# A two-layer hybrid encoder on one core: the four position-table writes stand ahead of the first-matrix loops of the first MLP

## The chip, the cores and the metric

One core of a Trainium2 chip runs the whole program, in one launch. The metric is the device time of an execution in microseconds (us). The kernel before took 2384.89 us, the median of 3 runs (2376.09 to 2386.47).

## The reference, cut to what matters

The trunk has two layers over 256 tokens of width 2048, in float32. Layer 0 mixes by dilated attention and a state-space scan side by side, layer 1 by a two-dimensional neighbourhood attention with a learned bias per head. A squared-ReLU MLP with hidden width 8192 follows each of them.

```python
def squared_relu_mlp(xn, w1, w2):
    hdn = jnp.square(jax.nn.relu(xn @ w1))
    return hdn @ w2

for i in range(DEPTH):                       # DEPTH = 2
    hn = rmsnorm(x, norm_mix[i])
    mix = mixer_ab(hn, ...) if i % 2 == 0 else mixer_c(hn, c_w_qkv[j], c_w_out[j], c_rpb[j])
    x = x + mix
    hn = rmsnorm(x, norm_mlp[i])
    x = x + squared_relu_mlp(hn, mlp_w1[i], mlp_w2[i])
return rmsnorm(x, norm_final)
```

In the neighbourhood attention the bias of a score depends on the head and on the row and column offset of key and query: `rpb[h, row_off + 7, clip(col_off + 15, 0, 30)]`.

## The kernel before, in words

Activations stay in SBUF, and the weights stream through it once, as 744 sub-blocks. The unit of the stream is a sub-block: 4 tiles of 128 rows by 256 columns, 512 KB. Four sub-blocks make a block of 256 output columns, and a block is 32 pairs of matmuls: each weight is split into a high and a low part, and line 1505 multiplies the high part by both parts of the activations (512 columns), line 1506 the low part by their high part (256 columns).

Four buffers each of `raw` and `whl` hold the stream. For sub-block n:

- **SyncE's queue** (`block.sync`, lines 285 to 455) waits until the low part of sub-block n-4 has been made (`lo_done`), and loads it into `raw` (line 449 for the output projection and the MLPs, line 439 for the projection of layer 1).
- **ScalarE** copies `raw` into the high part of `whl` (`high`, line 599) once the load has landed and TensorE is through with sub-block n-4.
- **VectorE** subtracts and so makes the low part (`low`, line 1007; its instructions are recorded at line 916).
- **TensorE** multiplies (`sub_mm`, line 1482) after `lo_done`.

Each engine runs its program in order. ScalarE and VectorE follow the same order for a block (`block_step`, lines 611 and 1061): sub-block 3 of this block, sub-blocks 0 to 2 of the next block, and then the results of this block: ScalarE takes the halves out of PSUM (`take_halves`, line 610), VectorE adds them (`ysum`) and, in a block of a first matrix, makes the squared ReLU and its two parts in `hid` (`squared_relu`, line 1034), in a block of a second matrix or of an output projection adds to `x` (`residual`, line 1022).

An MLP runs in four quarters. In each a loop of 8 blocks over the first matrix (`w1`) fills `hid`, and a loop of 8 blocks over the second matrix (`w2`) reads it. `mlp_stream` (line 272) lists these loops as 16 blocks per quarter, the first matrix at an offset of 0 and the second at 8. The output projection of layer 0 (`J_OUT0`, 8 blocks) stands ahead of the first MLP (`J_MLP0`, 64 blocks), the projection of layer 1 (`J_QKV1`) behind it.

Where the MLP begins, `x` has to be whole: after the last `x` of the output projection ScalarE makes the high parts of the normed activations (`act`, line 622, 16 tiles) and VectorE their low parts (line 1079, recorded at L919). TensorE's first matmul of the MLP waits for them.

The bias of layer 1 is read with a skew from a table in DRAM, `rpb_pad`, 64 rows of 16 x 889 numbers. `store_rpb(piece)` (line 371) writes 16 of these rows from the tile `rpbw` in one DMA of 889 KB. Ahead of piece 0 it waits for `rpb_zero` (GpSimd's clearing of `rpbw`, line 557), loads the table's 14 KB into `rpbw`, and waits for that load. SyncE's queue waits for all four writes (`rpb_out`) at line 428, ahead of the projection of layer 1. The streaming loop, with the place from which `store_rpb` is called:

```python
if J_MLP0 <= j0 < J_QKV1 and (j0 - J_MLP0) % 16 == 8:
    store_rpb((j0 - J_MLP0) // 16)
with sp.Fori(0, n // 2) as i:
    for p in range(8):
        sp.wait_ge(lo_done, i * 8 + (4 * j0 + p - 3))
        s = p % 4
        src = wk[:, SUBK * s:SUBK * (s + 1), bass.ds(i * (2 * BLK) + p // 4 * BLK, BLK)]
        sp.dma_start(raw[:, s], src).then_inc(raw_in[s], 16)
```

Of the kernel before, what the change touches and what calls it, by code (L numbers as in the profile page):

```python
# [58 lines left out]
J_MLP0 = J_OUT0 + 8  # L59
J_QKV1 = J_MLP0 + 64  # L60
# [35 lines left out]
def build(nc, ins, out):  # L96
# [7 lines left out]
    with ctx:  # L104
# [181 lines left out]
        def _(sp):  # L286
            def load_bias_c(h, b):
                for r in range(ROWS):
                    skew = bass.AP(tensor=rpb_dram.tensor, offset=(3 - r) * RPB_PAD + GRID_W - 1,
                                   ap=[[7 * RPB_PAD, HC], [HC * 7 * RPB_PAD - 1, GRID_W], [RPB_PAD, ROWS], [1, GRID_W]])  # L290
                    src = skew[bass.ds(h, 1)].rearrange("o p r c -> (o p) r c")
                    dst = bias_c[GRID_W * (r % 2):GRID_W * (r % 2 + 1), b, r // 2, :]
                    sp.dma_start(dst.rearrange("p (r c) -> p r c", r=ROWS), src).then_inc(bias_in[b], 16)
# [77 lines left out]
            def store_rpb(piece):  # L371
                rows = slice(GRID_W // 4 * piece, GRID_W // 4 * (piece + 1))
                if piece == 0:
                    sp.wait_ge(rpb_zero, 1)
                    sp.dma_start(rpbw[:, :, 48:48 + RPB_COLS], ins["c_rpb"][0, :, 4:11, :]).then_inc(rpb_in, 16)
                    sp.wait_ge(rpb_in, 16)
                sp.dma_start(rpb_dram[rows].rearrange("r h n -> h r n"), rpbw[:].rearrange("h r n -> h (r n)").unsqueeze(1)
                             .to_broadcast([HC, GRID_W // 4, 7 * RPB_PAD])).then_inc(rpb_out, 16)
# [46 lines left out]
            for j0, n, w in STREAM:  # L425
                wk = w.rearrange("(k p) n -> p k n", p=P)
                if j0 == J_QKV1:
                    sp.wait_ge(rpb_out, 16 * 4)
                    with sp.Fori(0, n // 6) as i:
                        for p in range(24):  # L430
                            block, s = p // 4, p % 4
                            if p % 12 == 8:
                                sp.wait_ge(sc_sum, i * 4 + (HA + p // 12 * 2))
                                for b in range(2):
                                    load_bias_c(i * 4 + (p // 12 * 2 + b), b)
                            sp.wait_ge(lo_done, i * 24 + (4 * j0 + p - 3))
                            src = wk[:, SUBK * s:SUBK * (s + 1),
                                     bass.ds(i * (2 * BLK) + (block % 3 * D + block // 3 * BLK), BLK)]
                            sp.dma_start(raw[:, s], src).then_inc(raw_in[s], 16)
                    continue  # L440
                if J_MLP0 <= j0 < J_QKV1 and (j0 - J_MLP0) % 16 == 8:
                    store_rpb((j0 - J_MLP0) // 16)
                with sp.Fori(0, n // 2) as i:
                    for p in range(8):
# [5 lines that stand above are left out]
# [1473 lines left out]
```

## Time and profile before

| | before |
|---|---|
| median of 3 runs | 2384.89 us (2376.09 to 2386.47) |
| the profiled execution | 2384.85 us, its span 2383.1 us |
| TensorE matmul busy | 2261.5 us (95%) |
| VectorE busy | 1634.6 us (69%) |
| ScalarE busy | 1036.7 us (44%) |
| DMA | 418.47 MB, mean 176 GB/s |
| table writes, at us of the span | first 602.5, last 1142.9 |

All times of rows are us from the start of the span. The profile names one line where a helper records an instruction, so the low parts of weights, the sums and the residual all stand at L916 and are told apart by their tiles. In a row of a timeline the bracket at the end gives the idle time of the engine ahead of the instruction and what ended it.

### The profile page before, as it was taken

How to read it: one execution, taken by the hardware profiler on the slowest of the kernel's cores; microseconds unless marked ns; L12 is line 12 of the kernel's file. 1: busy time of each engine (PE TensorE's matmuls, PEld its weight loads, DVE VectorE, ACT ScalarE, POOL GpSimd, SP SyncE). 2: the span in 40 equal slices, each digit the busy share in tenths (PEclk: the TensorE clock that was granted, in tenths of full speed). 3: DMA queues.
4: the chain of work that ended last, by engine and by line, in shares of the span. 5: the costliest groups of instructions: out<-in, count | busy, mean ns of one | idle time of the engine just before them, and what ended most of it. 6: DMA issues, size and time to landing. Idle time of an engine off the chain costs nothing.

```text
span 2383.1 us, 40168 instructions
## 1 busy us (share of the span) xinstructions
PE 2261.5 (95%) x13779; PEld 1965.2 (82%) x13779; DVE 1634.6 (69%) x2617; ACT 1036.7 (44%) x1457; POOL 285.2 (12%) x201
## 2 busy tenths in 40 slices
PE   6887696999999999999999999999999999999997
PEld 5776576888888888888888888888888888888886
DVE  7999638767656656656658777766765765765765
ACT  6542124454444444444445444445444444444442
POOL 3560013230000000000131000022000000000023
PEclk9999798999999999999999999999999999999999
DMA  7533543556755755755755665655565566565663
GB/s 199 159 117 123 116 136 111 157 161 199 196 186 186 204 180 185 209 185 177 209 185 162 188 188 173 189 174 163 190 201 185 185 194 185 191 194 180 197 189 115
DMA packets 439240, 418.47 MB, mean 176 GB/s; under 512 B 49664, under 2 KB 434896, under 8 KB 438640
## 3 DMA queue, kind: packets, MB, share of 16 engines
q1 hardware_dynamic: 435952, 414.30, 57.6%
q10 hardware_dynamic: 3200, 3.03, 0.4%
q8 instruction: 52, 0.85, 0.1%
q14 instruction: 36, 0.29, 0.0%
HBM read 406.87 MB, written 10.39 MB: 175 GB/s over the span
## 4 chain that ended last, share of the span: by engine, by line
PE 84%; DVE 12%; ACT 1%; issue 1%; DMA 1%; POOL 0%; SPq 0%; DVEq 0%; ACTq 0%
PE psum L1505 53%; PE psum L1506 27%; DVE whl L916 5%; DVE ysum L916 3%; DVE wv L916 1%; PE psum L1691 1%; PE psum L1672 1%; PE psum L1669 1%; DVE wst L916 1%; DMA raw<-in_mlp_w 0%; ACT whl L599 0%; DVE tmpd L916 0%; DMA xin<-in_x 0%; PE psum L1711 0%; DVE ss_a L1237 0%
## 5 line engine op out<-in xcount | busy, mean ns | idle before, releaser
L916 DVE TENSOR_TENSOR whl<-raw,whl 128x1024 fp32r<-128x1024 f32 x744 | 964.7, 1309 | 503.3 <-ACT whl L599 501.4
L599 ACT ACTIVATE whl<-raw 128x1024 fp32r<-128x1024 f32 x744 | 788.2, 1061 | 854.7 <-PE psum L1506 740.1
L1505 PE MATMUL psum<-act,whl 128*128 128x512 f32 x3072 | 1096.5, 401 | 43.8 <-DVE whl L916 32.7
L1506 PE MATMUL psum<-act,whl 128*128 128x256 f32 x3072 | 863.1, 281 | 0.0
L1505 PEld LDWEIGHTS psum<-act,whl 128*128 128x128 f32 x3072 | 583.8, 190 | 187.7 <-DVE whl L916 33.3
L1505 PE MATMUL psum<-hid,whl 128*128 128x512 f32 x2048 | 717.3, 396 | 1.1 <-DVE whl L916 1.1
L1506 PEld LDWEIGHTS psum<-act,whl 128*128 128x128 f32 x3072 | 585.8, 191 | 0.1
L1506 PE MATMUL psum<-hid,whl 128*128 128x256 f32 x2048 | 571.3, 279 | 0.0
L1505 PEld LDWEIGHTS psum<-hid,whl 128*128 128x128 f32 x2048 | 384.4, 188 | 93.9 <-DVE whl L916 1.4
L1506 PEld LDWEIGHTS psum<-hid,whl 128*128 128x128 f32 x2048 | 385.7, 188 | 0.0
L610 ACT ACTIVATE half<-psum 128x256 f32<-128x256 f32 x376 | 123.8, 381 | 345.6 <-PE psum L1506 344.8
L916 DVE TENSOR_TENSOR ysum<-psum,half 128x256 f32<-128x256 f32 x344 | 129.9, 419 | 163.6 <-ACT half L610 163.5
L481 POOL TENSOR_TENSOR ssum<-x 128x256 f32<-128x256 f32 x4 | 2.9, 727 | 1319.1 <-DVE x L916 1319.1
L1505 PE MATMUL psum<-whl,act 128*128 128x512 f32 x384 | 138.7, 403 | 6.6 <-DVE whl L916 6.6
L1506 PE MATMUL psum<-whl,act 128*128 128x256 f32 x384 | 108.2, 282 | 0.0
L1505 PEld LDWEIGHTS psum<-whl,act 128*128 128x128 f32 x384 | 72.7, 189 | 25.6 <-DVE whl L916 5.0
L1505 PE MATMUL psum<-o_c,whl 128*128 128x512 f32 x256 | 90.7, 399 | 0.3 <-DVE o_c L916 0.3
L484 POOL TENSOR_TENSOR sq<-x 128x256 f32<-128x256 f32 x60 | 61.7, 1028 | 187.6 <-DVE x L916 183.0
L1506 PEld LDWEIGHTS psum<-whl,act 128*128 128x128 f32 x384 | 73.1, 190 | 0.0
L1506 PE MATMUL psum<-o_c,whl 128*128 128x256 f32 x256 | 71.8, 281 | 0.0
L486 POOL TENSOR_TENSOR ssum<-ssum,sq 128x256 f32<-128x256 f32 x60 | 69.1, 1152 | 4.7
L916 DVE TENSOR_TENSOR x<-x,ysum 128x256 f32 (+1 forms) x160 | 60.1, 418 | 0.0
(195 smaller groups left out, 1529.4 us busy)
## 6 DMA issues: line engine op xcount, KB each, us to landing
raw<-in_mlp_w SPq DMA_DIRECT2D x512, 512.0 KB, 4.0
raw<-in_c_w_qkv SPq DMA_DIRECT2D x96, 512.0 KB, 4.6
raw<-in_ab_w_in SPq DMA_DIRECT2D x64, 512.0 KB, 4.1
raw<-in_ab_w_out SPq DMA_DIRECT2D x32, 512.0 KB, 4.3
raw<-in_c_w_out SPq DMA_DIRECT2D x32, 512.0 KB, 4.4
raw<-in_s_w_glu SPq DMA_DIRECT2D x8, 512.0 KB, 3.9
bias_c<-rpb_pad SPq DMA_DIRECT2D x64, 64.0 KB, 2.4
rpb_pad<-rpbw SPq DMA_DIRECT2D x4, 889.0 KB, 10.6
```

The costliest lines, as they stand in the source:

```text
L481: nc.gpsimd.tensor_tensor(ssum[:], x[:, 0], x[:, 0], ALU.mult).then_inc(ssum_done, 1)
L484: nc.gpsimd.tensor_tensor(sq[:], x[:, kt], x[:, kt], ALU.mult).then_inc(sq_done, 1)
L486: nc.gpsimd.tensor_tensor(ssum[:], ssum[:], sq[:], ALU.add).then_inc(ssum_done, 1)
L599: nc.scalar.activation(whl[:, s, :, 0, :], raw[:, s], ACT.Copy).then_inc(hi_done, 1)
L610: nc.scalar.activation(half[:, n], psum[:, banks + n, T:2 * T], ACT.Copy).then_inc(half_done, 1)
L916: return nc.vector.tensor_tensor(dst, s0, s1, op)
L1505: pe.matmul(bank, *big, start=first, stop=False, skip_group_check=True)
L1506: last = pe.matmul(bank[:, 0:T], *little, start=False, stop=final, skip_group_check=True)
L1669: pe.matmul(psum[rows, fwd, NC * pp:NC * (pp + 1)], mloc[:, p].rearrange("p j c -> p (j c)"), u2[:, p, g], start=first, stop=False, skip_g ...
L1672: pe.matmul(psum[rows, fwd, NC * pp + 1:NC * (pp + 1)], fa[0:NST, i, 2 * p + g].rearrange("p j c -> p (j c)"), wv[0:NST, p, i, NC * g:NC * ...
L1691: last = pe.matmul(dst, w(wp), m(mp), start=(c == 0 and p == 0), stop=(c == len(products) - 1 and p == 2), skip_group_check=True)
```

## The change

`store_rpb` is called for the same four pieces, once per quarter of the first MLP, but in front of the loop that streams the first matrix of the quarter instead of in front of the loop of its second matrix. Piece 0, with its load of `rpbw` and its two waits, so comes between the last load of layer 0's output projection and the first load of the MLP. The instructions, their sizes, their queue and the wait at line 428 stay.

```diff
-                if J_MLP0 <= j0 < J_QKV1 and (j0 - J_MLP0) % 16 == 8:
+                if J_MLP0 <= j0 < J_QKV1 and (j0 - J_MLP0) % 16 == 0:
                     store_rpb((j0 - J_MLP0) // 16)
```

## Rows read from the trace of the kernel before

**Rows 1.** The page: parts 1 and 4, by engine and by line.
```profile
PE 2261.5 (95%) x13779; PEld 1965.2 (82%) x13779; DVE 1634.6 (69%) x2617; ACT 1036.7 (44%) x1457; POOL 285.2 (12%) x201
...
PE 84%; DVE 12%; ACT 1%; issue 1%; DMA 1%; POOL 0%; SPq 0%; DVEq 0%; ACTq 0%
```

**Rows 2.** TensorE's waits from 512 to 1240 us: total, times, longest.
```profile
PE psum L1505 <- DVE act L919: 3.7, 1, 3.7
PE psum L1505 <- DVE whl L916: 1.1, 1, 1.1
```

**Rows 3.** The instructions of the tiles rpb_pad and rpbw: duration, first and last start.
```profile
L377 SPq DMA_DIRECT2D rpb_pad<-rpbw x4: 350/354/354, 602.5 to 1142.9; - x4
...
DMA to landing us min/median/max: 10.4/10.6/10.7
...
L557 POOL MEMSET rpbw<- x1: 832/832/832, 444.4 to 444.4; 16x889 f32 x1
...
L375 SPq DMA_DIRECT2D rpbw<-in_c_rpb x1: 347/347/347, 599.2 to 599.2; - x1
```

**Rows 4.** SyncE's queue around the first write: loads up to 598.6, then the store.
```profile
L449 SPq DMA_DIRECT2D raw<-in_mlp_w x1: 372/372/372, 598.6 to 598.6; - x1
...
599.23 0.35 SPq L375 DMA_DIRECT2D rpbw<-in_c_rpb  x1
602.52 0.35 SPq L377 DMA_DIRECT2D rpb_pad<-rpbw  x1
603.21 5.24 SPq L449 DMA_DIRECT2D raw<-in_mlp_w  x2
```

**Rows 5.** Timelines of ScalarE and VectorE, then TensorE, behind the first write.
```profile
614.50 1.06 ACT L599 ACTIVATE whl<-raw 128x1024 fp32r<-128x1024 f32 x1 [8.07 <-DMA raw<-in_mlp_w]
...
618.49 0.64 ACT L610 ACTIVATE half<-psum 128x256 f32<-128x256 f32 x2
...
619.75 0.75 DVE L916 TENSOR_TENSOR ysum<-psum,half 128x256 f32<-128x256 f32 x2
...
616.88 0.50 PE L1505 MATMUL psum<-hid,whl 128*128 128x512 f32 x1 [1.07 <-DVE whl L916]
```

**Rows 6.** SyncE's queue where the output projection ends: its last load.
```profile
L449 SPq DMA_DIRECT2D raw<-in_ab_w_out x1: 373/373/373, 502.6 to 502.6; - x1
```

**Rows 7.** Timelines of ScalarE, VectorE and TensorE at the start of the MLP.
```profile
521.20 0.66 ACT L610 ACTIVATE half<-psum 128x256 f32<-128x256 f32 x2 [1.79 <-PE psum L1506]
521.74 6.49 ACT L622 ACTIVATE act<-x,gcol 128x256 fp32r<-128x256 f32 x16
...
521.61 0.76 DVE L916 TENSOR_TENSOR ysum<-psum,half 128x256 f32<-128x256 f32 x2 [0.95 <-ACT half L610]
522.29 0.75 DVE L916 TENSOR_TENSOR x<-x,ysum 128x256 f32 x2
522.95 8.09 DVE L919 SCALAR_TENSOR_TENSOR act<-x,gcol,act 128x256 fp32r<-128x256 f32 x16
...
524.80 0.47 PE L1505 MATMUL psum<-act,whl 128*128 128x512 f32 x1 [3.72 <-DVE act L919]
```

**Rows 8.** Busy time by stretch: PE, PEld, DVE, ACT, POOL, then granted clock.
```profile
524.80:527.00 2.20, 2.20 (x9) 1.91 (x10) 2.20 (x4) 2.20 (x7) 1.12 (x2) 0.65 0.00 0
527.00:529.00 2.00, 2.00 (x8) 1.71 (x8) 2.00 (x7) 2.00 (x5) 0.00 (x0) 0.53 0.03 8
529.00:531.00 2.00, 2.00 (x14) 1.75 (x13) 2.00 (x7) 1.47 (x2) 0.00 (x0) 1.00 0.00 0
```

**Rows 9.** Timelines behind the second write: SyncE's queue, ScalarE, VectorE.
```profile
781.07 0.35 SPq L377 DMA_DIRECT2D rpb_pad<-rpbw  x1
782.12 23.01 SPq L449 DMA_DIRECT2D raw<-in_mlp_w  x9
...
793.74 1.06 ACT L599 ACTIVATE whl<-raw 128x1024 fp32r<-128x1024 f32 x1 [5.19 <-DMA raw<-in_mlp_w]
...
794.84 1.23 DVE L916 TENSOR_TENSOR whl<-raw,whl 128x1024 fp32r<-128x1024 f32 x1 [3.12 <-ACT whl L599]
```

**Rows 10.** TensorE at the second quarter's change from first to second matrix.
```profile
797.89 0.40 PE L1505 MATMUL psum<-hid,whl 128*128 128x512 f32 x1
```

**Rows 11.** Where the first quarter's second matrix ends: last load, ScalarE, TensorE.
```profile
L449 SPq DMA_DIRECT2D raw<-in_mlp_w x1: 373/373/373, 688.4 to 688.4; - x1
...
707.71 0.66 ACT L610 ACTIVATE half<-psum 128x256 f32<-128x256 f32 x2 [1.83 <-PE psum L1506]
...
707.43 0.40 PE L1505 MATMUL psum<-act,whl 128*128 128x512 f32 x1
```

**Rows 12.** The page, part 6: landing of a small load on another queue.
```profile
t5tab<-in_t_bias ACTq DMA_DIRECT2D x1, 1.0 KB, 5.1
```

## The prediction

> **What bounds the kernel now.** I read the page's engine shares and its chain first. TensorE's matmuls are busy for 95% of the span, and the chain that ends last lies on TensorE for 84% of it [rows 1]. A transfer that moves on SyncE's queue is therefore worth only what it takes from or adds to TensorE's idle time. The second view is the list of TensorE's waits over the whole first MLP, 512 to 1240 us. It has two entries: 3.7 us once, for the activations at the MLP's start, and 1.1 us once, for a weight's low part [rows 2]. Four writes stand in this stretch, from 602.5 to 1142.9 us, each landing after some 10.6 us [rows 3]. So three of four cost nothing today, and all that the change could win there is the 1.1 us wait of the first one.
>
> Third, I followed that first write. SyncE's queue issues the last first-matrix load at 598.6, the small load of the table at 599.23, waits for it until 602.52, issues the write, and comes to the next weight load at 603.21 [rows 4]. ScalarE gets that sub-block's data at 614.50, after 8.07 us of idling; TensorE stands still for 1.07 us and starts at 616.88 [rows 5]. The write delays the loads behind it: from the small load's issue to the first usable weights 614.50 - 599.23 = 15.3 us go by. TensorE has four sub-blocks in hand, which is nearly enough.
>
> Fourth, I read the place to which piece 0 goes. There the output projection ends, and TensorE already idles 3.72 us, until 524.80, for the first activation tiles [rows 7]. This is the second wait of rows 2, and it is a chain through ScalarE and VectorE, not a wait for weights.
>
> **The change part by part.** *Removed: piece 0 at 599 us.* Without a write between the loads, the change from first to second matrix looks like the other changes, where even with a write TensorE passes without a gap [rows 10]. The saving is the 1.07 us gap [rows 5]: **-1.1 us**. It can't be more, since there is no other wait of that kind in the stretch [rows 2], and I see no reason for less.
>
> *Added: piece 0 at the MLP's start.* The last load of the output projection is issued at 502.6 [rows 6]. In rows 4 the small load followed such a load by 599.23 - 598.6 = 0.6 us, so it will be issued at 503.2. Its wait for GpSimd's clearing costs nothing, since the clearing ran at 444.4 [rows 3]. From here I lay the whole sequence of rows 4 and 5 over the new place: everything is earlier by 599.23 - 503.2 = 96.0 us. ScalarE's first copy of MLP weights starts at 614.50 - 96.0 = 518.5, the third ends in time for the halves at 618.49 - 96.0 = 522.5, and VectorE, which has three low parts to make first, reaches the sum at 619.75 - 96.0 = 523.7.
>
> TensorE doesn't miss these weights: it wants the first at 524.8 in any case. But in ScalarE's and VectorE's programs the sub-blocks 0 to 2 of the MLP's first block stand *ahead* of the last results of the output projection, and behind these stand all 16 activation tiles. Before, ScalarE took the halves at 521.20 and VectorE began the sum at 521.61 [rows 7]. After, the sum begins at 523.7, later by **2.1 us**. Behind it the order is fixed and nothing in it gets shorter: the sum, the residual (to 522.95 before), the first activation tiles, the first matmul at 524.80 [rows 7]. TensorE's wait grows from 3.7 to 5.8 us and its first matmul comes at 526.9. What is queued behind the waiting instructions is just this chain, and GpSimd's squares of the last two tiles of `x`, which shift with it. VectorE is busy with activations until 531.0 today and still in time, and the whole group shifts together, so no second wait follows. The later loads of the block have this time to catch up: sub-block 3 is copied by ScalarE only behind the 16 activation tiles (6.49 us [rows 7]).
>
> How sure is the 2.1? It rests on two transfers. The small load took 3.3 us (599.23 to 602.52 [rows 4]); the slowest like it on the page took 5.1 [rows 12], which would add 1.8. From the write's issue to the weights it was 12.0 us at the first write and 793.74 - 781.07 = 12.7 at the second [rows 5, 9], which adds 0.7. Upper bound 2.1 + 1.8 + 0.7 = 4.6 us. Lower bound 0: a chain that isn't held up. A gain is excluded, since the weights cannot come earlier than today. I take 2.1, because rows 4 and 5 are the same instructions in the same order.
>
> *The clock.* Behind the 3.72 us wait the granted clock is 0.65 for 2.2 us and 0.53 for 2.0 us, and 1.00 from 529 on [rows 8]: the level of 1.2 GHz for most of that stretch, then 2.4. It loses 2.2 x 0.35 + 2.0 x 0.47 = 1.7 us of work. With a wait of 5.8 us the low stretch may fall partly into the idle time, at best saving the 1.7, or last twice as long, at worst adding 1.7. I take 0, the middle. The trace agrees here with the Trainium skill, "TensorE: Matmul & The Clock Gate", Part 1: idle time brings the array to half rate and sustained work releases it, at a point that varies from run to run. By that page a longer wait is still one ramp, which would leave the sum as it is or let it slip a little either way.
>
> *Moved: pieces 1 to 3.* They go to where the second matrix of a quarter ends. There the last load is issued at 688.4 and TensorE turns to the next matrix at 707.43 [rows 11]: 19.0 us. At today's place this is 781.07 - 0.6 = 780.5 to 797.89, 17.4 us [rows 9, 10]. So the new place has 1.6 us more in hand, because the residual is a shorter task for VectorE than the squared ReLU and the low part behind it comes sooner. Laid over the new place, the write is issued at 689.0, ScalarE's copy starts at 689.0 + 12.7 = 701.7, and the low part, which began 1.1 us after the copy and took 1.23 [rows 9], is ready at 704.0, 3.4 us before TensorE wants it. No activations are renewed at these three places, so no chain hangs on the halves, which are wanted at 707.71 [rows 11] with three copies 1.5 us apart done by 701.7 + 3 x 1.5 = 706.2. Cost 0; cover gone, each would cost what piece 0 does today, 1.1 us, so the bounds are 0 and 3 x 1.1 = 3.2. I take 0, by their own rows at a tighter place. The wait at line 428 is met even earlier than today.
>
> **The sum**: -1.1 + 2.1 + 0 + 0 = **+1.0 us**. Against the profiled execution (2384.85 us; its span of 2383.1 and 1.75 around it) this gives 2385.9 us. That execution stands 0.04 us from the median of the runs, so the same number holds for the median. A measurement of this kernel can tell about 0.5%, 11.9 us, from no change, so I expect **no difference that can be measured**.
>
> **The rivals.**
>
> *Hidden at the boundary.* The idle 3.7 us swallows the write, and only the saving remains: 2384.85 - 1.1 = 2383.8 us. For it speaks that TensorE wants its first weights only at 524.8, some 4 us after they are ready by my overlay. Against it speaks the order in ScalarE's and VectorE's programs. It decides if the three low parts are made by 521.6, that is if the weights land 2.1 us sooner than behind the first write. The Trainium skill, "DMA: Bandwidth & Descriptors", section "Queues, rings and completion order", has descriptors consumed in ring order but allows a later transfer to finish its writes first. By that a weight load might pass the 889 KB write; its ring order speaks for the delay. The trace shows the delay: the loads behind every write let ScalarE idle for 5.19 and 8.07 us [rows 5, 9].
>
> *A longer stall, and slower.* The place is TensorE's first matmuls of the MLP. After 5.8 us of idling the clock stays low twice as long, which adds 1.7: 2385.9 + 1.7 = 2387.6 us. It decides if the low clock lies wholly on matmuls, as in rows 8, and comes a second time. Beyond 0.5% it gets only from a stall 11 us longer than mine, that is if the small load took 14 us instead of 3.3 and held SyncE's queue so long.
>
> *Three exposed writes.* Pieces 1 to 3 cost 1.1 us each: 2385.9 + 3.2 = 2389.1 us. It needs a landing over 3.4 us later than behind today's second write.
>
> That the change doesn't do what it says can be left out: the offsets of the four first-matrix loops in the list are multiples of 16, and the output projection stands outside the condition.
>
> **How the numbers follow.** My forecast, 2385.9, has 0.55; hidden 0.15; longer stall 0.2; three exposed writes 0.07; something beyond 0.5% 0.03, as the rest. The terms alone reach from -1.1 - 1.7 = -2.8 to 4.6 + 1.7 + 3.2 - 1.1 = +8.4 us. The extreme sum needs all bounds at once, so I cut the top to +6: 2391. The runs of the kernel before lie from 2376.09 to 2386.47, so a median of a few runs may well fall on the lower side with no cause in this change, and the bottom of the range is that lowest run: 2376. All four named cases lie within 0.5%, so same has 0.94; faster by over 0.5% has 0.02, since no case leads there and only the spread of runs could, and slower by over 0.5% has 0.04.
>
> **What would show each step.** In the changed kernel's profile: the small load at 503.2 and the first write at 506.5 us; ScalarE's copy of the first MLP weights at 518.5, with an idle time that a DMA ends; VectorE's last sum of the output projection at 523.7 instead of 521.61; TensorE's wait for the activations 5.8 us instead of 3.7; no wait of TensorE for a low part at the first quarter's second matrix; and no gap behind the other three writes. I am wrong in the mechanism if the wait at the start of the MLP stays 3.7, and wrong in a size if it grows by other than about 2 us, or if the low clock behind it is clearly longer or shorter than 4 us. A wait for a low part at any start of a first matrix would bear out the third rival.

## The result and the profile after

| | before | after |
|---|---|---|
| median of 18 runs | 2385.36 us (2372.86 to 2387.36) | 2374.95 us (2373.17 to 2391.78) |
| profiled execution | 2384.85 us | 2377.03 us |
| its span | 2383.1 us | 2375.2 us |

The ratio is 0.9969, with a 95% interval of 0.9956 to 0.9983: 0.3% faster, clear of noise, where the forecast was 2385.9 us. The runs of the kernel before stand in two groups: 4 of the 18 lie from 2372.86 to 2376.09, the other 14 from 2384.00 to 2387.36, with nothing between. Of the changed kernel 17 lie from 2373.17 to 2377.03 and one at 2391.78. What makes two groups is the subject of the experiments.

First the steps that were forecast. SyncE's queue after, where the output projection ends:

```profile
505.42 0.35 SPq L375 DMA_DIRECT2D rpbw<-in_c_rpb  x1
508.59 0.35 SPq L377 DMA_DIRECT2D rpb_pad<-rpbw  x1
509.28 5.24 SPq L449 DMA_DIRECT2D raw<-in_mlp_w  x2
```

This execution reaches the place 2.2 us later than the forecast's 503.2, because all of it ran later from the first layer on (ScalarE took the halves of the block before at 512.38 instead of 510.11). ScalarE, VectorE and TensorE behind it, after:

```profile
520.66 1.06 ACT L599 ACTIVATE whl<-raw 128x1024 fp32r<-128x1024 f32 x1 [6.67 <-PE psum L1506]
...
524.63 0.64 ACT L610 ACTIVATE half<-psum 128x256 f32<-128x256 f32 x2
...
525.90 0.75 DVE L916 TENSOR_TENSOR ysum<-psum,half 128x256 f32<-128x256 f32 x2
...
529.08 0.76 PE L1505 MATMUL psum<-act,whl 128*128 128x512 f32 x1 [5.72 <-DVE act L919]
```

From the small load to VectorE's sum it is 525.90 - 505.42 = 20.48 us; the forecast had 20.5 from rows 4 and 5. TensorE's wait grew from 3.7 to 5.7. These are the rows that answer to rows 7, and all are as laid out, 2.2 us later. (The first row names TensorE as the releaser, which had long been done; the two copies behind it name the load.) TensorE's waits in the whole first MLP, after, which answer to rows 2:

```profile
PE psum L1505 <- DVE act L919: 5.7, 1, 5.7
```

The 1.1 us wait is gone, and pieces 1 to 3 brought none. At the second quarter the weights wait for the write, and TensorE doesn't (ScalarE after, where rows 11 are before):

```profile
703.86 1.06 ACT L599 ACTIVATE whl<-raw 128x1024 fp32r<-128x1024 f32 x1 [3.46 <-DMA raw<-in_mlp_w]
705.37 1.06 ACT L599 ACTIVATE whl<-raw 128x1024 fp32r<-128x1024 f32 x1 [0.44 <-DMA raw<-in_mlp_w]
707.03 1.06 ACT L599 ACTIVATE whl<-raw 128x1024 fp32r<-128x1024 f32 x1 [0.60 <-PE psum L1506]
709.88 0.66 ACT L610 ACTIVATE half<-psum 128x256 f32<-128x256 f32 x2 [1.79 <-PE psum L1506]
```

So where do the 8 to 10 us come from? Not from a wait. The view to look at is the busy time by stretch, with the number of matmuls behind PE's busy time, in stretches in which TensorE is busy throughout and at full clock. Before:

```profile
560.00:600.00 40.00, 40.00 (x232) 34.96 (x232) 29.24 (x54) 17.84 (x23) 0.00 (x0) 1.00 0.56 176
640.00:1240.00 600.00, 600.00 (x3398) 520.30 (x3398) 375.43 (x570) 254.98 (x321) 26.23 (x23) 1.00 0.63 190
1700.00:2300.00 600.00, 600.00 (x3464) 524.70 (x3463) 388.29 (x609) 259.39 (x325) 4.37 (x4) 1.00 0.61 189
```

After:

```profile
560.00:600.00 40.00, 40.00 (x233) 35.24 (x232) 27.32 (x47) 17.57 (x23) 0.00 (x0) 1.00 0.62 198
640.00:1240.00 600.00, 600.00 (x3463) 529.03 (x3462) 382.02 (x577) 259.66 (x325) 30.73 (x27) 1.00 0.65 194
```

In the same 600 us TensorE does 3398 matmuls before and 3463 after, at a busy time of 100% and a granted clock of 1.00 in both. A pair of matmuls takes 2 x 600 / 3398 = 353.1 ns before and 346.5 ns after. Before, the first MLP starts at the quicker pace too (232 matmuls in 40 us ahead of 600 us), and the second MLP runs at it. The starts of the matmuls show it one by one (they are given to 10 ns): from one 512-column matmul to the next it is 0.36 us before and 0.35 after. Before, at 700 us:

```profile
700.01 0.40 PE L1505 MATMUL psum<-hid,whl 128*128 128x512 f32 x1
700.25 0.28 PE L1506 MATMUL psum<-hid,whl 128*128 128x256 f32 x1
700.37 0.40 PE L1505 MATMUL psum<-hid,whl 128*128 128x512 f32 x1
```

After, at 700 us:

```profile
699.89 0.39 PE L1505 MATMUL psum<-hid,whl 128*128 128x512 f32 x1
700.12 0.28 PE L1506 MATMUL psum<-hid,whl 128*128 128x256 f32 x1
700.24 0.39 PE L1505 MATMUL psum<-hid,whl 128*128 128x512 f32 x1
```

The pace before changes at 616.88, at the first matmul behind the 1.07 us wait [rows 5], and it lasts to the next wait, at the end of the first MLP. Averaged over the recorded starts of the 512-column matmuls, a pair takes 346.7 ns from 532.78 to 615.29 us (238 pairs) and 353.3 ns from 617.33 to 1249.80 us (1790 pairs). The slow stretch is 56 blocks of 32 pairs, 1792 pairs, and 1792 x (353.3 - 346.7) = 11.8 us. The wait cost 1.1 us, and what it left behind cost ten times that. Whether this reading holds was the question for the runs; theory A below is this reading, theory B says that the transfers slow the stream.

### The profile page after: what moved, and what is told of

It reads as the page before. It is cut to its first block, busy times and chain, and to the rows that moved or that the text cites. A ratio compares the mean times of both kernels' runs of the same rounds, so it can differ in the third digit from the quotient of the medians.

```text
span 2375.2 us, 40168 instructions
## 1 busy us (share of the span) xinstructions
PE 2251.5 (95%) x13779; PEld 1966.6 (83%) x13779; DVE 1636.0 (69%) x2617; ACT 1036.9 (44%) x1457; POOL 284.3 (12%) x201
## 4 chain that ended last, share of the span: by engine, by line
PE 84%; DVE 12%; issue 1%; ACT 1%; DMA 1%; SPq 0%; POOL 0%; DVEq 0%; ACTq 0%
PE psum L1505 53%; PE psum L1506 27%; DVE whl L916 5%; DVE ysum L916 3%; DVE wv L916 1%; PE psum L1691 1%; PE psum L1672 1%; PE psum L1669 1%; DVE wst L916 1%; DVE act L919 0%; DMA raw<-in_mlp_w 0%; ACT whl L599 0%; DMA xin<-in_x 0%; DVE tmpd L916 0%; PE psum L1711 0%
```

## Experiments

### e1: piece 0 alone goes back

```diff
-                if J_MLP0 <= j0 < J_QKV1 and (j0 - J_MLP0) % 16 == 0:
+                if J_MLP0 <= j0 < J_QKV1 and (j0 - J_MLP0) % 16 == (8 if j0 < J_MLP0 + 16 else 0):
```

> Piece 0 stands again ahead of the first quarter's second matrix, pieces 1 to 3 stay ahead of first matrices. Theory A (TensorE's pace): in the profile before, matmul pairs of the MLP follow each other every 346.7 ns up to 615.5 us and every 353.3 ns from the restart at 616.88 behind the 1.07 us wait, to the end of the first MLP. The pace is set where TensorE restarts after a wait, and it holds for 56 blocks x 32 pairs x 6.6 ns = 11.8 us. So piece 0 alone makes the difference: this kernel has the 1.1 us wait, mostly the 353.3 ns pace behind it, the 3.7 us wait at the MLP's start, and takes as long as the kernel before, about 2385 us, with a fast run now and then near 2374. Theory B (traffic): the writes beside second-matrix loads slow the stream, each by its share: with three of four writes moved, the time lies three quarters of the way to the changed kernel, about 2377.5.

Median 2384.77 us (2383.57 to 2389.50, 12 runs); the ratio to the kernel before is 1.0008 (0.9983 to 1.0033). In the profile of e1 the 1.3 us wait is back, and with it the slow pace from there on:

```profile
PE psum L1505 <- DVE whl L916: 1.3, 1, 1.3
```

```profile
640.00:1240.00 600.00, 600.00 (x3398) 520.28 (x3397) 375.55 (x569) 254.31 (x318) 26.27 (x23) 1.00 0.64 190
```

Theory A's number held and theory B's 2377.5 didn't. No run of the 12 was near 2374.

### e2: pieces 1 to 3 go back

```diff
-                if J_MLP0 <= j0 < J_QKV1 and (j0 - J_MLP0) % 16 == 0:
+                if J_MLP0 <= j0 < J_QKV1 and (j0 - J_MLP0) % 16 == (0 if j0 < J_MLP0 + 16 else 8):
```

> Piece 0 stays at the MLP's start, pieces 1 to 3 go back ahead of the second matrices. Theory A: no wait of TensorE for a low part in the first MLP, pace 346.7 ns all through it, 5.7 us wait at its start, time as the changed kernel, about 2375. Theory B: three of four writes are back, about 2382.5.

Median 2375.11 us (2374.18 to 2377.87, 12 runs), ratio 0.9970 (0.9946 to 0.9994), as the changed kernel. The pace from e2's stretches:

```profile
640.00:1240.00 600.00, 600.00 (x3464) 524.71 (x3463) 381.83 (x576) 259.63 (x325) 30.69 (x27) 1.00 0.65 194
```

Three of the four writes stand where they stood before, and it makes no difference. All of the change's effect is piece 0.

### e3: only the small load is issued early

```diff
                 if piece == 0:
-                    sp.wait_ge(rpb_zero, 1)
-                    sp.dma_start(rpbw[:, :, 48:48 + RPB_COLS], ins["c_rpb"][0, :, 4:11, :]).then_inc(rpb_in, 16)
                     sp.wait_ge(rpb_in, 16)
...
+                if j0 == J_MLP0:
+                    sp.wait_ge(rpb_zero, 1)
+                    sp.dma_start(rpbw[:, :, 48:48 + RPB_COLS], ins["c_rpb"][0, :, 4:11, :]).then_inc(rpb_in, 16)
                 if J_MLP0 <= j0 < J_QKV1 and (j0 - J_MLP0) % 16 == 8:
```

> All four writes at their places of before; only the 14 KB load of the table is issued at the MLP's start, and waited for at the first write, when it has long landed. Theory A: the first write now delays the loads by 3.3 us less, TensorE has no wait at the first change of matrix (as at the other three), nothing there resets its pace, and the wait at the MLP's start stays 3.7 us: 2385.4 - 1.1 - 11.8 = about 2372.5, faster than both. Theory B: the writes are all beside second-matrix loads, so as before less 1.1, about 2384.

Median 2371.51 us (2367.62 to 2373.95, 12 runs), ratio 0.9957 (0.9931 to 0.9982). The writes stand beside the second matrices, all four, as before. The queue of e3 at the first write, ScalarE behind it, and TensorE's waits (its lines are one higher from here on):

```profile
599.54 0.35 SPq L375 DMA_DIRECT2D rpb_pad<-rpbw  x1
600.23 8.76 SPq L450 DMA_DIRECT2D raw<-in_mlp_w  x3
```

```profile
611.73 1.06 ACT L600 ACTIVATE whl<-raw 128x1024 fp32r<-128x1024 f32 x1 [4.98 <-DMA raw<-in_mlp_w]
```

```profile
PE psum L1506 <- DVE act L920: 3.7, 1, 3.7
```

Without the 3.3 us for the small load in SyncE's queue the weights come soon enough, and TensorE has no wait at all at the first write. The wait at the MLP's start is 3.7 us, not 5.7. This is the best version of the study: its 12 runs and the 12 of e2, taken beside each other, don't overlap (the slowest of e3 2373.95, the fastest of e2 2374.18), and the medians differ by 3.6 us.

### e4: eight waits without a transfer

```diff
-                    loop_blocks(j0 + 16 * qu + 8, 8, from_hid, by_count(hid_ready, h0 + 16 * qu, 4))
+                    loop_blocks(j0 + 16 * qu + 8, 8, from_hid, by_count(hid_ready, h0 + 16 * qu, 16))
```

> The changed kernel, in which TensorE, ahead of each of the eight second-matrix loops, waits for all 16 tiles of the hidden activations at once instead of for four at a time; no transfer is touched. This makes eight waits of some 3.7 us (the last tiles are ready that long after the last first-matrix matmul) with a low clock of some 1.7 us behind each: about 2375 + 8 x 5.4 = 2418 if the pace were always 346.7 ns. Theory A: behind each restart the pace of pairs is either 346.7 or 353.3 ns and stays so until the next wait; each slow stretch of 16 blocks adds 3.4 us, so up to 2445, and runs of this kernel spread widely. Theory B: pace 346.7 ns everywhere that no write is near, 2418 with little spread.

Median 2438.84 us (2435.85 to 2443.83, 6 runs), ratio 1.0239 (1.0200 to 1.0277). The eight waits are there, 15.6 us for the four of each MLP. The spread was smaller than theory A had it, as a sum of eight separate draws would make it. Stretches of e4 behind the first, third, fourth, fifth and sixth wait:

```profile
640.00:690.00 50.00, 50.00 (x290) 44.10 (x290) 28.39 (x36) 21.40 (x27) 0.00 (x0) 1.00 0.62 190
...
1015.00:1100.00 85.00, 85.00 (x483) 73.73 (x483) 46.83 (x63) 36.22 (x46) 0.00 (x0) 1.00 0.69 196
1200.00:1240.00 40.00, 40.00 (x233) 35.27 (x232) 23.30 (x29) 17.60 (x23) 13.60 (x13) 1.00 0.64 194
...
1800.00:1940.00 140.00, 140.00 (x794) 121.44 (x793) 87.61 (x134) 58.94 (x74) 0.00 (x0) 1.00 0.60 186
1980.00:2100.00 120.00, 120.00 (x694) 105.81 (x693) 74.58 (x112) 52.13 (x66) 0.00 (x0) 1.00 0.62 186
```

Divided out, pairs take 344.8, 352.0, 343.3, 352.6 and 345.8 ns (a short stretch gives them to within some 3 ns). Within one execution, with the same code and no write anywhere near the second MLP, the pace goes slow behind one wait and quick behind the next. By the averaged starts the stretches behind the third and the fifth wait are slow (353.3 ns) and the other six are quick (346.7).

Two slow stretches are 6.8 us, and with the expected 2418 that is 2425, some 12 us short of the profiled 2437.00. The missing part is the clock. The expectation took 1.7 us for it, but behind the first wait the granted clock is 0.50 from 624 to 628 us and 0.55 to 630, with TensorE busy for 1.32, 2.00 and 2.00 us of the three stretches of 2 us: 0.66 + 1.00 + 0.90 = 2.6 us. So the estimate is 8 x (3.9 + 2.6) + 6.8 = 58.8 us over the changed kernel; the spans differ by 2435.2 - 2375.2 = 60.0.

### e5 and e6: a transpose behind and ahead of the wait

The kernel before, with this in e5 (e6 has the transpose without the wait ahead of it):

```diff
+                    if j0 == J_MLP0 and qu == 0:
+                        pe.wait_ge(lo_done, 4 * (j0 + 8) + 1)
+                        pe.transpose(psum[:, 7, T:T + P], ident[:], ident[:])
                     loop_blocks(j0 + 16 * qu + 8, 8, from_hid, by_count(hid_ready, h0 + 16 * qu, 4))
```

> The kernel before, all writes at their places of before, with one more instruction on TensorE: at the first quarter's second matrix, behind the wait for the first low part and ahead of its first matmul, a transpose of the identity into unused PSUM columns. In the profiles so far every stretch of matmuls behind a float32 transpose or a float32 matmul (lines 1711, 1480, 1786) has pairs every 346.7 ns. Theory A (the pace is an own state of TensorE's stream, set at a restart): the 1.1 to 1.4 us wait stays and the pace behind it is 346.7 ns: 2385.4 - 11.8 + 0.2 = 2373.8, in nearly every run. Theory B (transfers, or the wait itself, slow the stream behind it): nothing changes, about 2385.

> As e5, but the transpose stands ahead of the wait. It is the control for a change of code alone. Theory A: the wait comes after it and sets the pace anew, so mostly 353.3 ns, about 2385.5. If one more instruction or its place in the code were what helps, this kernel would take about 2373.8 too.

e5: median 2383.91 us (2370.53 to 2398.18), 5 of 12 runs from 2370.53 to 2373.14 and the others from 2383.45 on. e6: 2385.09 us (2381.79 to 2396.11), none of 12 below 2381. The kernel before, beside them, had 12 of 35 runs below 2376. So the transpose doesn't set the pace: 5 of 12 is no other share than 12 of 35. That expectation failed. But e5's profiled execution happened to be a quick one, and shows the wait and the quick pace together, with the transpose between them:

```profile
616.45 0.33 PE L1811 MATMUL psum<-ident 128*128 128x128 f32 x1 [1.14 <-DVE whl L916]
```

```profile
640.00:1240.00 600.00, 598.32 (x3452) 522.74 (x3450) 382.79 (x580) 259.67 (x328) 30.69 (x27) 1.00 0.64 194
1570.00:1630.00 60.00, 60.00 (x347) 52.91 (x347) 36.22 (x43) 26.08 (x32) 26.21 (x23) 1.00 0.62 188
```

All transfers stand as in the kernel before, the wait is 1.14 us, and the span is 2368.7 us instead of 2383.1. The quick runs of the kernel before, of which none was profiled, stand at the same times, so this is most likely what they look like inside. (The stretch up to 1240 here has a little idle time, since the MLP ends earlier.) Layer 1's output projection, the second row, was quick too, where before it was slow; that is another 1.7 us.

### e7 and e9: one wait of 1.7 us without a transfer, at two places

The changed kernel with this in e7:

```diff
+                    if j0 == J_MLP0 and qu == 0:
+                        pe.wait_ge(tiles_out, tile0(j0 + 8))
                     loop_blocks(j0 + 16 * qu + 8, 8, from_hid, by_count(hid_ready, h0 + 16 * qu, 4))
```

> The changed kernel, in which TensorE waits at the first quarter's second matrix for VectorE's sum of the last first-matrix block: a wait of some 1.4 us at the place of the old one, with no transfer near it. Theory A: pace 353.3 ns from there to the end of the first MLP: 2375 + 1.2 + 11.8 = about 2388. Theory B: no write is near, so only the wait is added: about 2376.2.

Median 2388.08 us (12 runs). They stand in two groups: 2373.89, 2374.34, 2377.33 and 2379.01, then seven from 2387.65 to 2390.20, and one of 2405.48. The profiled one was of the quick group, so the slow pace behind this wait is read from the times and not from a trace. A wait for VectorE, with no transfer touched, brings a slow group into a kernel that had one run of 18 above 2378.

In e9 the same wait stands at the third quarter:

```diff
+                    if j0 == J_MLP0 and qu == 2:
+                        pe.wait_ge(tiles_out, tile0(j0 + 16 * qu + 8))
```

> As e7 (the changed kernel with one wait for VectorE's sum, no transfer touched), but the wait stands at the third quarter's second matrix instead of the first's. Theory A: the slow pace can only start there, 24 blocks ahead of the end of the first MLP, so it costs 24 x 32 x 6.6 ns = 5.1 us: runs in two groups, near 2376.5 and near 2381.6, where e7 has them near 2376 and near 2388. If the wait itself cost the 12 us wherever it stands, the slow group would stay near 2388.

Median 2381.33 us (12 runs): three from 2373.41 to 2376.76, two at 2379.20 and 2379.48, six from 2381.28 to 2384.06, one of 2398.33. The heavy group lies some 6 us below that of e7, because less of the MLP is left for the pace (24 blocks instead of 56). In both the wait is the same; the wait in e9's timeline of TensorE, and in e7's:

```profile
974.79 0.47 PE L1505 MATMUL psum<-hid,whl 128*128 128x512 f32 x1 [1.72 <-DVE ysum L916]
```

```profile
620.45 0.47 PE L1505 MATMUL psum<-hid,whl 128*128 128x512 f32 x1 [1.72 <-DVE ysum L916]
```

So the loss isn't in the wait; it fits the length of the stretch behind it. This too is read from the times, since the profiled run of e9 was a quick one. The groups of e9 are less sharp than those of e7, and the two ran on different chips, where the medians of the kernel before were 2385.40 and 2384.83.

### e8: e3 with transposes in layer 1

```diff
-                exact(psum[:, 6 + b, 0:T], ...).then_inc(pv_mm, 1)
+                last = exact(psum[:, 6 + b, 0:T], ...)
+                if behind:
+                    last = pe.transpose(psum[:, 6 + b, T:T + P], ident[:], ident[:])
+                last.then_inc(pv_mm, 1)
```

`behind` is set for the second head of each pair in layer 1.

> e3 (the table's small load issued early), and in layer 1's projection a transpose of the identity behind each second output of a pair of heads, 8 in all. In the profiles the matmuls behind these outputs (line 1691) have pairs every 353.3 ns until the next transposes, and in the output projection to its end. Theory A: behind each of 7 such places 56 pairs get 6.6 ns shorter, 0.37 us, and the output projection's 232 pairs 1.5 us, 4.1 us in all, against 8 times some 0.25 us for the transposes: about 2371.5 - 2.1 = 2369.4. Without a pace that a transpose sets: 2371.5 + 2 = 2373.5.

Median 2371.63 us (2369.22 to 2386.42, 12 runs), as e3 (which ran on another chip), and two runs near 2386. The gain of 2 us didn't come. The traces show how far the transposes worked. In layer 1's projection TensorE multiplies weights in turn with the attention's own matmuls, and never waits. Before:

```profile
1260.00:1560.00 300.00, 300.00 (x1791) 264.72 (x1790) 226.68 (x399) 146.48 (x242) 21.60 (x16) 1.00 0.61 182
...
1302.93 0.40 PE L1505 MATMUL psum<-act,whl 128*128 128x512 f32 x1
...
1322.36 0.40 PE L1505 MATMUL psum<-whl,act 128*128 128x512 f32 x1
```

Between these two starts, behind the outputs of a pair of heads, lie 55 pairs: 19.43 us / 55 = 353.3 ns. The same stretch in e8, with the transpose ahead of it, has 54 pairs between these starts:

```profile
1292.35 0.40 PE L1506 MATMUL psum<-act,whl 128*128 128x512 f32 x1
...
1311.07 0.40 PE L1506 MATMUL psum<-whl,act 128*128 128x512 f32 x1
```

That is 18.72 us / 54 = 346.7 ns. Of the seven such stretches of e8 four have the quick pace and three, with the same transpose ahead of them, the slow one; four are worth 4 x 54 x 6.6 ns = 1.4 us, less than the 2 us that the expectation gave for the transposes themselves. In the other ten traces all seven are slow, the eight behind the attention's scores too, and the eight behind the attention's own transposes (line 1711) are quick. So the pace also changes where TensorE doesn't wait, and there the matmuls ahead of a stretch bear on it.

Layer 1's output projection in e8, and in e3, where it was quick with no transpose:

```profile
1570.00:1630.00 60.00, 60.00 (x342) 52.02 (x341) 36.28 (x45) 25.66 (x32) 24.98 (x23) 1.00 0.60 183
```

```profile
1570.00:1630.00 60.00, 60.00 (x348) 52.91 (x347) 36.22 (x43) 25.69 (x32) 25.48 (x23) 1.00 0.62 187
```

In the output projection TensorE waits once more behind the transposes, for a short time only (e8's row):

```profile
PE psum L1506 <- DVE o_c L917: 0.2, 1, 0.2
```

Behind this wait, of 0.2 to 0.3 us, the output projection is slow in seven of the eleven traces and quick in four. That the wait draws the pace fits this, but wasn't tried by itself.

## Why the prediction was wrong

*Removed: piece 0 at 599 us.* This is the step that failed. It priced the removal at the idle time, -1.1 us, and said "It can't be more, since there is no other wait of that kind in the stretch". The 1.1 us of idling did go, but the removal was worth some 13 in most runs: 1.1 for the wait and 11.8 for the slower pace behind it. The list of waits can't show the 11.8, because TensorE is busy at full clock all that time, and I took the busy share of 95% [rows 1] for the whole of TensorE's cost. The trace of before has it for whoever counts the matmuls, here a stretch of the first MLP and one of the second:

```profile
874.00:1054.00 180.00, 180.00 (x1021) 155.98 (x1020) 112.96 (x176) 76.69 (x96) 0.00 (x0) 1.00 0.63 190
2012.00:2192.00 180.00, 180.00 (x1040) 157.43 (x1039) 115.44 (x178) 77.65 (x97) 0.00 (x0) 1.00 0.60 187
```

The same loop, the same 180 us busy, 1021 matmuls and 1040. I read the busy time and not the count.

*Added: piece 0 at the MLP's start.* Right, in mechanism and in size: 20.5 us from the small load to VectorE's sum forecast, 20.48 measured; a wait of 5.8 forecast, 5.7 measured.

*The clock.* I took 0 between a gain and a loss of 1.7. Busy time by stretch, after, answers to rows 8:

```profile
529.00:531.00 2.00, 1.92 (x6) 1.66 (x7) 2.00 (x4) 2.00 (x6) 1.20 (x2) 0.50 0.32 112
531.00:533.00 2.00, 2.00 (x8) 1.71 (x7) 2.00 (x6) 1.98 (x4) 0.00 (x0) 0.50 0.04 8
533.00:535.00 2.00, 2.00 (x9) 1.74 (x8) 2.00 (x6) 0.89 (x1) 0.00 (x0) 0.61 0.00 0
535.00:537.00 2.00, 2.00 (x13) 1.76 (x12) 1.45 (x2) 0.00 (x0) 0.00 (x0) 1.00 0.00 0
```

The loss is 1.92 x 0.50 + 2.00 x 0.50 + 2.00 x 0.39 = 2.7 us against 1.7, so +1.0: the low clock lasted longer, and partly lay in the idle time (0.68 from 527 to 529 us, where TensorE did nothing). This is the rival of the longer stall with a smaller price; e2 kept the 5.7 us wait and e3 the 3.7, and of the 3.6 us between them the wait (2.0) and the clock (1.0) explain 3.0. The length of the wait isn't all that counts: where layer 1's projection begins, the kernel before waits 3.72 us too, and there it loses 1.97 x 0.50 + 2.00 x 0.50 + 2.00 x 0.33 = 2.6 us (from 1254 to 1260). The Trainium skill, "TensorE: Matmul & The Clock Gate", Part 1, has the throttled state as the default, which activity releases. The trace agrees: behind the wait the granted clock rose once, from 0.50 to 1.00, and stayed there.

*Moved: pieces 1 to 3.* Right at 0. ScalarE's copy was laid out for 701.7 and came at 703.86, 2.2 us later, as the halves behind it did (709.88 instead of 707.71), so it keeps its distance, and TensorE had no gap; e2, with these three back at their old places, took as long.

*The sum.* Terms as measured: -1.1 - 11.8 + 2.0 + 1.0 = -9.9 us, where I had +1.0. The medians differ by -10.4, the spans of the profiled executions by -7.9; the profile after reaches the MLP 2.3 us later, which is no work of the change and closes that gap. Where neither kernel has the slow pace, the forecast comes near: 13 of the 29 runs of the kernel before that stand beside e1 to e4 lie from 2371.86 to 2375.80, and the changed kernel's median is 2374.95.

*The runs' spread.* I read 2376.09 to 2386.47 as spread "with no cause in this change". Seen with all runs at hand, one of the three was of the quick group and two of the slow, and e5's profile makes the pace the likely cause of both. A group of times 10 us apart with nothing between asks for a cause.

*The rivals.* Hidden at the boundary is refuted by the 5.7 us wait. Three exposed writes is refuted by the list of waits after. The kernel's median left my range of 2376 to 2391 at the bottom, by 1 us.

What stays open: why a stretch of matmuls gets one pace or the other. It is known from the runs that both follow a wait of 3.9 us with a low clock behind it and nothing else between (e4's trace); that a wait of 1.1 to 1.3 us was followed by the slow pace (the traces of before and e1), one of 1.7 us in the profiled runs by the quick one (e7, e9) and in others, by their times, by the slow one; that neither a load nor a write is needed for it (e4); that in an MLP the pace then holds for hundreds of microseconds; that a transpose ahead of the matmuls doesn't decide it (four of seven stretches in e8); and that in layer 1's projection it changes without a wait. That e1 and e6 had no quick run in 12 each, where the kernel before had between 2 of 17 and 13 of 29 in the four comparisons, isn't explained. Nor is a third group: 4 of 29 and 2 of 35 runs of the kernel before lie between 2398.00 and 2400.41, e5, e6, e7 and e9 have one run each from 2396.11 to 2405.48, and e8 has two near 2386. They stand some 11 to 17 us above the middle of the group below them. A slow pace through the whole second MLP would cost 2048 x 6.6 ns = 13.5 us by estimate, but no such run was profiled, and in the ten traces without e4's waits the second MLP has the quick pace.

## What to carry to other kernels

A short wait of the engine that bounds the kernel can cost many times its length. Before a removed wait is priced at its idle time, compare the rate of work (instructions per busy microsecond) ahead of the wait and behind it, and against another stretch of the same loop. Where runs of one kernel stand in groups, look for what switches between them before calling it noise. And a transfer of which the result is needed for the next one belongs far ahead in the queue: moving the 14 KB load alone was worth more than moving the four writes.

## What the runs showed of the hardware that was not expected

- At a granted clock of 1.00 and a busy share of 100%, the same loop of 512- and 256-column matmuls ran at two paces, 346.7 and 353.3 ns per pair (3464 and 3398 matmuls in 600 us), 1.9% apart. In the first MLP the pace held until TensorE next waited, 56 blocks later; between the attention's matmuls in layer 1's projection it changed with no wait at all (353.3 and 346.7 ns, before and e8).
- Which one it gets isn't fixed by the program: in one execution of e4, two of eight like stretches were slow and six quick, and e7's 12 runs split into 4 and 7, with some 12 us between the groups, and one of 2405.48.
- Behind a wait of 3.72 us the low clock cost 1.7 us of work at one place of the kernel before and 2.6 us at another.
- The 889 KB write from 16 partitions landed after 10.4 to 10.9 us, and the 512 KB load issued right behind it was in use 12 us after the write's issue, where such loads alone land in 4.0.
